# Cutting the first two tiles of three stages into pieces of six and two chunks, and sending four more quarters through block transposes and DRAM

**Profile.** How to read it: one execution, slowest core, us unless ns; L and a number is a source line. 1 busy time by engine, 2 the same in 40 slices (tenths; PEclk the granted TensorE clock), 3 DMA queues, 4 the chain that set the end, 5 groups by cost and what they waited for, 6 DMA issues and landing times.

```text
span 2196.2 us, 25752 instructions
## 1 busy us (share of the span) xinstructions
PE 2183.4 (99%) x9918; PEld 1811.5 (82%) x9918; DVE 1304.4 (59%) x1565; ACT 1028.1 (47%) x1241; POOL 142.7 (6%) x240
## 2 busy tenths in 40 slices
PE   9999999999999999999999999999999999999998
PEld 7888888887888888888888888888888888888887
DVE  5755656666455645546676878665555555554444
ACT  5544444443444444444544666454444444444443
POOL 0010101011000000000111100110001000100000
PEclk9999999999999999999999999999999999999999
DMA  8775656577754657667788756686777777776654
GB/s 298 215 228 176 204 170 212 184 228 223 216 164 149 209 179 230 199 206 284 234 256 250 230 183 200 195 246 211 212 211 225 220 211 211 229 233 195 193 193 154
DMA packets 228387, 464.70 MB, mean 212 GB/s; under 512 B 16312, under 2 KB 16576, under 8 KB 227392
## 3 DMA queue, kind: packets, MB, share of 16 engines
q1 hardware_dynamic: 212128, 409.00, 60.1%
q0 software_dynamic: 15712, 53.49, 8.1%
q10 hardware_dynamic: 448, 0.86, 0.1%
HBM read 437.59 MB, written 25.69 MB: 211 GB/s over the span
## 4 chain that ended last, share of the span: by engine, by line
PE 96%; DMA 2%; DVE 1%; ACT 0%; issue 0%; POOL 0%; SPq 0%; ACTq 0%; DVEq 0%
PE ps L1515 31%; PE ps L1517 30%; PE ps L1516 30%; DMA stage<-bounce 1%; PE ps L1406 1%; PE ps L1428 1%; PE ps L1375 1%; DMA bounce<-tmp 1%; DMA raw<-in_w_mem_kv 0%; DVE w_lo L886 0%; PE ps L1417 0%; DVE tmp L1047 0%; POOL stage L526 0%; ACT w_hi L580 0%; DVE stage L1042 0%
## 5 line engine op out<-in xcount | busy, mean ns | idle before, releaser
L886 DVE TENSOR_TENSOR w_lo<-raw,w_hi 128x1024 fp32r<-128x1024 f32 (+1 forms) x776 | 931.8, 1211 | 768.9 <-ACT w_hi L580 768.1
L580 ACT ACTIVATE w_hi<-raw 128x1024 fp32r<-128x1024 f32 (+1 forms) x776 | 810.9, 1050 | 917.6 <-PE ps L1517 841.8
L1515 PE MATMUL ps<-w_hi,xT_hi 128*128 128x512 f32 x1088 | 430.2, 395 | 1.2 <-DVE w_lo L886 1.2
L1517 PE MATMUL ps<-w_hi,xT_lo 128*128 128x512 f32 x1088 | 424.2, 390 | 0.0
L1516 PE MATMUL ps<-w_lo,xT_hi 128*128 128x512 f32 x1088 | 423.6, 389 | 0.0
L1515 PE MATMUL ps<-w_hi,u2T_hi 128*128 128x512 f32 x704 | 274.0, 389 | 0.0
L1517 PE MATMUL ps<-w_hi,u2T_lo 128*128 128x512 f32 x704 | 273.9, 389 | 0.0
L1516 PE MATMUL ps<-w_lo,u2T_hi 128*128 128x512 f32 x704 | 273.9, 389 | 0.0
L1515 PEld LDWEIGHTS ps<-w_hi,xT_hi 128*128 128x128 f32 x1088 | 204.3, 188 | 43.6 <-DVE w_lo L886 2.5
L1517 PEld LDWEIGHTS ps<-w_hi,xT_lo 128*128 128x128 f32 x1088 | 204.2, 188 | 43.4
L1516 PEld LDWEIGHTS ps<-w_lo,xT_hi 128*128 128x128 f32 x1088 | 204.5, 188 | 40.9
(11 more groups left out here) (267 smaller groups left out, 2255.9 us busy)
## 6 DMA issues: line engine op xcount, KB each, us to landing
raw<-in_w_in SPq DMA_DIRECT2D x368, 512.0 KB, 4.5
raw<-in_w_ffn_gate SPq DMA_DIRECT2D x88, 512.0 KB, 4.4
raw<-in_w_ffn_up SPq DMA_DIRECT2D x88, 512.0 KB, 4.5
raw<-in_w_ffn_down SPq DMA_DIRECT2D x88, 512.0 KB, 4.6
raw<-in_w_out SPq DMA_DIRECT2D x64, 512.0 KB, 4.9
bounce<-tmp POOLq DMA_DIRECT2D x41, 512.0 KB, 3.3
stage<-bounce POOLq DMA_DIRECT2D x164, 128.0 KB, 5.2
raw<-in_w_mem_kv SPq DMA_DIRECT2D x32, 512.0 KB, 5.5
```

The lines of the kernel that those rows point to most:

```text
L580: nc.scalar.activation(w_hi[:, s, 0:per], raw[:, s, 0:per], ACT.Copy).then_inc(hi_ready, 1)
L886: nc.vector.tensor_tensor(w_lo[:, s, 0:per], raw[:, s, 0:per], w_hi[:, s, 0:per].bitcast(F32), ALU.subtract)\
L1515: nc.tensor.matmul(bank(2 * par + t), x_hi, w_hi[:, s, k], start=first, stop=False)
L1517: ins = nc.tensor.matmul(bank(2 * par + t), x_lo, w_hi[:, s, k], start=False, stop=last)
```

**Old kernel.**

| what | before |
|---|---|
| time, median of 3 runs | 2197.05 us (2196.7 to 2197.06) |
| the profiled execution's own time | 2197.97 us |
| its span | 2196.2 us |
| TensorE (PE) busy | 2183.4 us, 99% |
| VectorE (DVE) busy | 1304.4 us, 59% |
| ScalarE (ACT) busy | 1028.1 us, 47% |
| 16 DMA engines | 464.70 MB, mean 212 GB/s |
| granted TensorE clock, share of full speed | 0.999 |
| first four chunks of the second input (1099.71 to 1110.60 us), a fourth of that | 2.72 us |
| one split, high part on ScalarE, low part on VectorE | 1.06 us, 1.23 us |
| high part and low part of a turned quarter, four operations each | 1.71 us, 1.67 us |

**Reference program.**

```python
# end of the first block
    x = x + jnp.einsum('bsd,de->bse', merged, w_out[layer])
    return rms_norm(x, norm_final_g)
...
# second block
    u = rmsnorm(h, ln1_w[l])
    proj = jnp.einsum('bsd,de->bse', u, w_in[l])
    lru_x, lru_g, q, k, v, ret_g = jnp.split(proj, SPLITS, axis=-1)
...
    h = h + jnp.einsum('bse,ed->bsd', y, w_out[l])
    u = rmsnorm(h, ln2_w[l])
    ff = jax.nn.silu(jnp.einsum('bsd,df->bsf', u, w_ffn_gate[l])) * jnp.einsum('bsd,df->bsf', u, w_ffn_up[l])
    h = h + jnp.einsum('bsf,fd->bsd', ff, w_ffn_down[l])
```

**Patch.** The first two tiles of `w_out`, of the second input and of the feed-forward are cut into pieces: six chunks of the first tile, six of the second, two of the first, two of the second. The last quarter of the merge, the last of `w_out` and the second and last of `w_out2` no longer go through TensorE's transposes but through block transposes and DRAM, so `through_stage` and what it selected is gone. The quarters of the first tiles of three pairs land in buffers of their own (`far_u`, `far_u2`) instead of `stage`. Posting and use move to other chunks (`post_at`, `job_at`, `late_at`), and the scaling of the second input is done in two halves at two chunks.

```diff
-            or kind[0] == "res" and kind[2] in {"u": (0, 1, 2), "u2": (0, 2), "out": ()}[kind[3]])
+            or kind[0] == "res" and kind[3] != "out")
...
+        far_u = at("far_u", [P, NT, NW], F32, 160)
+        far_u2 = at("far_u2", [P, NT, NW], F32, 176)
...
+        def cut(tile, par, a, b, follow):
+            return dict(tile, par=par, part=(a, b), follow=follow)
+
+        def cut_pair(tiles):
+
+
+            one, two, *rest = tiles
+            pieces = [cut(one, 0, 0, 6, True), dict(cut(two, 1, 0, 6, False), late_at=3), cut(one, 0, 6, 8, False),
+                      dict(cut(two, 1, 6, 8, False), behind=bool(rest))]
+            if rest:
+                rest[0].update(post_at=5, job_at=6)
+                rest[1].update(late_at=4, post_at=5, job_at=6)
+            return pieces + rest
+
+        def tiles_out():
+            return cut_pair(res_tiles(w_out, "m", x1, 0, what="u") + res_tiles(w_out, "m", x1, 1, what="u"))
+
+        def merge_last(n):
+            return dict(post=("mix", 1, "last", n), par=1)
 
         def late_in(tile, late):
 
 
+            if "late_at" in tile:
+                return tile["late_at"]
...
-                    cut(one, 0, 7, 8, False), cut(two, 1, 7, 8, False), three, four]
+                    cut(one, 0, 7, 8, False), dict(cut(two, 1, 7, 8, False), behind=True),
+                    dict(three, post_at=5, job_at=6), dict(four, late_at=4, post_at=5, job_at=6)]
...
+            carry(18, 18)
+            carry(19, 19, 2 * NT + 1, far_u)
+            carry(20, 22, 2 * NT + 2)
             norm_root(2, r_first)
             norm_root(3, R["u"]["r"])
-            carry(21, 21)
-            pool.wait_ge(h_made, 1)
+            carry(23, 23, to=far_u)
...
+            prev = merge_last(NG - 1)
+            tiles = tiles_out()
+            first_u = dict(tiles[2], late=False)
+            tail_hooks(tiles[:4], "act_hooks", {15: [lambda: post(first_u, 2)]})
+            tiles[4]["act_hooks"] = {2: [lambda: post_job(first_u, False)], 7: [lambda: use(first_u["post"], far_u)]}
+            prev = chain(tiles, prev)
             tiles = tiles_two()
-            tiles[4]["act_hooks"] = {7: [lambda: act.wait_ge(spilled, 16 * NT)]}
+            first_lx = dict(tiles[2], late=False)
+            tail_hooks(tiles[:4], "act_hooks", {15: [lambda: post(first_lx, 2)]})
+            tiles[4]["act_hooks"] = {7: [lambda: use(first_lx["post"], far_u)]}
+            tiles[6]["act_hooks"] = {7: [lambda: act.wait_ge(spilled, 16 * NT)]}
...
+            first_gate = dict(tiles[2], late=False)
+            tail_hooks(tiles, "act_hooks", {15: [lambda: post(first_gate, 2)]})
...
+                if bounced(kind) and prev.get("behind"):
+                    dve.wait_ge(b_out, 16 * (w.n["b"] + 1))
...
-                    if h == pos(tile, 5 if unit else 4 if prev and prev["post"][0] == "res" and bounced(prev["post"]) and prev["post"][3] == "u" else 3):
+                    if h == pos(tile, tile.get("post_at", 5 if unit else 4 if prev and prev["post"][0] == "res" and prev["post"][3] == "u" else 3)):
                         post(prev, h + 1)
...
-            def second_input():
-                for t in range(NT):
-                    ins = nc.vector.scalar_tensor_tensor(x1[:, t], x1[:, t], r_first[:, t:t + 1], g_row1[:, :], ALU.mult, ALU.mult)
-                ins.then_inc(h_made, 1)
+            def second_input(t):
+                nc.vector.scalar_tensor_tensor(x1[:, t], x1[:, t], r_first[:, t:t + 1], g_row1[:, :], ALU.mult, ALU.mult)\
+                    .then_inc(h_made, 1)
...
+            first_u = dict(tiles[2], late=False)
+
+            def turn_first_u():
+                dve.wait_ge(row_made, 1)
+                turn_blocks()
+
+            tail_hooks(tiles[:4], "dve_hooks", {
+                14: [lambda: dve.wait_ge(in_res, 16 * NT), lambda: dve.wait_ge(in_g1, 16)],
+                15: [lambda: post(first_u, 2, turn=False)]})
+            tiles[4]["dve_hooks"] = {0: [turn_first_u], 3: [lambda: post_job(first_u, False)], 7: [lambda: use(first_u["post"], far_u)]}
+            prev = chain(tiles, prev)
             tiles = tiles_two()
-            tiles[1]["dve_hooks"] = {1: [u_factors], 6: [second_input]}
+            first_lx = dict(tiles[2], late=False)
+            tail_hooks(tiles[:4], "dve_hooks", {
+                7: [u_factors], 11: [lambda: second_input(0)], 12: [lambda: second_input(1)],
+                15: [lambda: post(first_lx, 2, turn=False)]})
+            tiles[4]["dve_hooks"] = {0: [turn_blocks], 7: [lambda: use(first_lx["post"], far_u)]}
...
+            tail_hooks(tiles, "dve_hooks", {7: [lambda: last_factors("u2", 4)],
+                                           15: [lambda: post(first_gate, 2), lambda: dve.wait_ge(acc_free[0], w("a0"))]})
...
-                if through_stage(prev["post"]):
-                    pe.wait_ge(st_ready, w("st", 1))
-                    if w.n["j0"]:
-                        pe.wait_ge(tx_free[0], w("j0"))
-                    kind = prev["post"]
-                    src, c0 = (kind[1], kind[2] * QUAD) if kind[0] == "res" and kind[3] == "u2" else (stage, 0)
-                    transposes(lambda t, c: src[:, t, (c0 + c) * P:(c0 + c + 1) * P], 4 * NW, QUAD).then_inc(tx_done[0], 1)
-                w.count_job(prev)
...
-            for k in range(NG // 2):
-                tiles = res_tiles(w_out, "m", x1, k, what="u")
-                if k == 0:
-                    tiles[0]["need"] = {0: [lambda: pe.wait_ge(b_used, 17)], 6: [quads_ready]}
-                prev = chain(tiles, prev)
+            prev = merge_last(NG - 1)
+            tiles = tiles_out()
+            tiles[0]["need"] = {0: [lambda: pe.wait_ge(b_used, 17)]}
+            tiles[2]["need"] = {6: [lambda: pe.wait_ge(b_used, 18)]}
+            first_u = tiles[2]
+            tail_hooks(tiles[:4], "pe_hooks", {15: [lambda: post(first_u)]})
+            prev = chain(tiles, prev)
             tiles = tiles_two()
-            tiles[0]["need"] = {0: [lambda: pe.wait_ge(b_used, 19)], 4: [lambda: pe.wait_ge(b_used, 20)], 6: [quads_ready]}
+            tiles[0]["need"] = {0: [lambda: pe.wait_ge(b_used, 20)], 4: [lambda: pe.wait_ge(b_used, 21)]}
+            tiles[2]["need"] = {6: [lambda: pe.wait_ge(b_used, 22)]}
+            first_lx = tiles[2]
+            tail_hooks(tiles[:4], "pe_hooks", {15: [lambda: post(first_lx)]})
...
-            tiles[0]["need"] = {0: [quads_ready, lambda: pe.wait_ge(b_used, 29)], 4: [lambda: pe.wait_ge(b_used, 30)], 6: [quads_ready]}
+            tiles = cut_pair(tiles_ffn(0))
+            tiles[0]["need"] = {0: [lambda: pe.wait_ge(b_used, 32)], 4: [lambda: pe.wait_ge(b_used, 33)]}
+            tiles[2]["need"] = {6: [lambda: pe.wait_ge(b_used, 34)]}
+            first_gate = tiles[2]
+            tail_hooks(tiles, "pe_hooks", {15: [lambda: post(first_gate)]})
```

More of the change, by code:

```diff
@@ L51 @@
 class Walk:
[L57 removed]
+    NAMES = ("g", "a0", "a1", "z", "j0", "j1", "h0", "h1", "sq", "u", "link", "b", "bh")
     def __init__(self):
@@ L98, in count_post @@
     def count_post(self, prev):
-        kind = prev["post"]
-        if not through_stage(kind):
-            self.step(f"a{prev['par']}")
-        if kind[0] in ("silu", "ffg"):
+        self.step(f"a{prev['par']}")
+        if prev["post"][0] in ("silu", "ffg"):
             self.step("z")
-    def count_job(self, prev):
-        if through_stage(prev["post"]):
-            self.step("st", "j0", *(("h0",) if split_job(prev["post"]) else ()))
-def through_stage(kind):
-    return (kind[0] == "res" and kind[3] != "out" and not bounced(kind) or kind[0] == "mix" and kind[2] == "end")
 def bounced(kind):
     return (kind[0] in ("turn", "ffu") or kind[0] == "rope" or kind[0] == "mix" and kind[2] == "last"
-            or kind[0] == "res" and kind[2] in {"u": (0, 1, 2), "u2": (0, 2), "out": ()}[kind[3]])
+            or kind[0] == "res" and kind[3] != "out")
 def split_job(kind):
@@ L378, in tiles_two @@
                 out_[8 + n]["ret"] = n
-            return out_
+            return cut_pair(out_)
         def tiles_ffn(n):
@@ L513, in ret_root, with carry @@
                 nc.gpsimd.tensor_tensor(ret_rstd, ret_var, mneg_c[:, :], ALU.pow).then_inc(r_rstd, 1)
-            def carry(first, last, squares=0):
+            def carry(first, last, squares=0, to=stage):
                 for b in range(first - 1, last):
@@ L696, in post_job @@
                 if kind[0] == "res":
-                    if through_stage(kind):
-                        act.wait_ge(st_ready, w("st", 1))
-                    elif bounced(kind) and kind[3] == "u":
+                    if kind[3] == "u":
                         act.wait_ge(row_made, kind[2] + 1)
@@ L703, in post_job, with use @@
                     tile_squares(prev)
-                if kind[0] == "res" and through_stage(kind):
+                if bounced(kind) and prev.get("late", True):
+                    late.append((kind, unit))
+            late = []
```

(133 more changed lines are left out.)

71 lines of the change are left out of this document (19 added, 52 removed).

**Forecast.** TensorE, busy 99% of the span, was taken to bound the kernel: 2197.05 less 3.5 for transposes gives 2193.5, plus 1.7 of new waits gives 2195.2 us, range 2193.0 to 2198.5.

**Outcome.** Run time stayed within half a per cent, up by 0.49%.

| | before | changed |
|---|---|---|
| time, median | 2197.06 us (6 runs, 2195.32 to 2197.73) | 2208.00 us (6 runs, 2204.77 to 2210.97) |
| ratio | | 1.0049 (95% interval 1.0039 to 1.0059) |
| the profiled execution's own time | 2197.97 us | 2205.45 us |
| its span | 2196.2 us | 2203.5 us |
| `w_out`, first matmul to the next stage's first | 88.0 us | 89.1 us |

A forecast was written before the change was run, and what follows sets the result against it.

The forecast's parts named there:

- What goes away: On TensorE: four groups of eight transposes leave, each 0.87 us on the chain of waits, together 3.5 us.
- The last quarter of the second input: Posted at chunk 4, used at chunk 9: chunk 10 about a microsecond late, 1.2 us of new waits.
- the projections after it: At the projections following the second input: 0.5 us of new waits.
- the feed-forward pair: At the feed-forward input: one chunk more and no scaled copy, so no new waits.
- a latency of the last quarter: Trip through DRAM from block transpose's end to use: 13.1 us, about five chunks; the cut should give twelve.
- The strongest way to slower: Trips slowed by spill and weight traffic land two chunks late at two boundaries; blocked splits cost about 8 us; slower 0.10.

The follow-up runs named there:

- the feed-forward's part: Kernel before with only feed-forward tiles in pieces and the second and last quarters of `w_out2` by block transposes and DRAM: 2201.78 us, ratio 1.0020.
- this part alone: Kernel before with only the second input's first two tiles in pieces and the last `w_out` quarter by block transposes and DRAM: 2197.36 us, ratio 1.0000.

**Why the prediction was wrong.**

The forecast was 2195.2 us, no measurable change; the kernel took 2208.0 us, 0.49% more.

**The main cause.** A finished tile is a quarter of the next stage's input, and its trip is the block transpose, the store to DRAM, the loads back and the use. The trips are links of one chain. There is one DRAM buffer, so a quarter's store waits until the one ahead has landed; ScalarE and VectorE work in a fixed order, so the third quarter is turned only after the second has been used, and weight splits stand behind both. The change puts the second quarter's trip right behind the first one's, at `w_out` by the cut, at `w_out2` by sending the second quarter through DRAM at all; each later quarter comes late, and with it the splits behind it. With these two second quarters turned on TensorE and all cuts and other trips as changed, the time fell from 2208.0 to 2199.65 us, three quarters of the loss. Part by part: with only the cut of `w_out` and its trips the kernel took 2203.9 us, and 2198.5 us with its second quarter on TensorE; with only the feed-forward's part 2201.8 us, and 2196.3 us with the second quarter of `w_out2` on TensorE. The kernel before took 2197.5 us. In these runs the places in the program that belong to the second quarter's trip moved with it, in `w_out2` also the third quarter's; how much of the 5.45 us there is the trip and how much the place is not shown.

**What goes away: right.** Four groups of eight transposes at 0.87 us were counted, and they left TensorE. Where almost nothing came in for it, with the last quarter of `w_out2` alone sent through DRAM, the kernel was 1.1 us faster by the medians (ratio 0.9994, 0.9984 to 1.0003, so not clear of noise), about the 0.87 us of one group.

**The last quarter of the second input: right in size, in part by luck.** It was forecast to arrive just too late, to make chunk 10 late and to cost 1.2 us of waits there. With this part alone TensorE's matmuls start 0.66 and 0.52 us late at chunks 8 and 10, 1.2 us together, and the time is that of before (2197.36 us, ratio 1.0000). In the changed kernel, where TensorE came there later, it was 0.25 us.

**The step that failed.** The sum charged new waits to the last quarter of the second input (1.2 us) and to the projections after it (0.5 us), and for the feed-forward pair it said "so I take none there". It took the trip as a latency of the last quarter (13.1 us; to the use the trace has 13.0), and the second and third quarters as coming when they came before. But six chunks of the second tile now run before the last two of the first, so the first quarter of `w_out` is ready six chunks later, and its trip and the next follow back to back: 15.1 us each from the issue of the store to the use, the second one waiting 2.0 us for the buffer. In the profile the second quarter is used 5.3 us later than before, the third 5.4 us, and TensorE waits for the splits behind them: 1.1 us at chunk 30 of `w_out`, 1.0 and 1.8 us at chunks 4 and 5 of the second input. At `w_out2` the pieces were there before; what is new is a trip for the second quarter, with later places for the second and third: with it the third is turned 8.1 us ahead of the first feed-forward matmul, without it 15.8 us. TensorE then waited 3.0 us at chunk 4 (2.6 us in the changed kernel), and trip and places together cost 5.45 us in time.

**The strongest way to slower: right in place, wrong in cause and size.** It named late trips and blocked splits at two boundaries, but put them down to the spill and the weight traffic, for 8 us. The waits stand at chunk 30 of `w_out` and chunks 4 and 5 of the second input, ahead of the spill, and at chunk 4 of the feed-forward, and most of the loss goes with one trip less at each boundary. Traffic has a smaller share: the second quarter's store took 5.0 us to the issue of the loads back, against 3.4 before.

**What was not counted at all** is the clock. In the profiles of four of these kernels it was granted at half, 1.2 of 2.4 GHz, in a stretch close behind a wait of 1.8 to 3.0 us, and each time about 1.5 us were lost by the starts of the matmuls; after the wait of 2.6 us in the feed-forward of the changed kernel it stayed full.

**What stays open.** With both second quarters on TensorE 2.1 us over the kernel before remain, where 1.7 us less were to be had. The profile shows a wait of 1.8 us and the half clock at the start of `w_out`, with weights late beside the merge quarter's store, a place where the forecast also had nothing; no run took that store away alone in the changed kernel. The three parts add up to 10.6 us (6.4, -0.1 and 4.3), the whole is 10.9.

**What to carry to other kernels.**

Before a cut is made to give the last piece more time, write down when the first pieces become ready: finishing them later squeezes every hand-over behind them into less time. Where hand-overs share one buffer and one in-order engine, add up the whole ring (turn, store, load, use, next turn), not the latency of one pass: in the changed kernel one round took 22.4 us from the third quarter's turn to the fourth's (1092.73 to 1115.08 us), eight chunks of 2.72 us. And a transpose of 0.87 us on the bottleneck engine can be the cheaper way, if it takes one link out of such a ring: here it gave back 5.4 us at `w_out`.

**What the runs showed of the hardware.**

The granted TensorE clock read half (0.50 or 0.51) in stretches close behind waits of 1.77 us (changed kernel, 1118.80 to 1122.20 us), 1.82 us (`w_out` part alone, 1096.80 to 1100.20), 2.99 us (feed-forward part alone, 1488.38 to 1491.50) and 1.81 us (second quarters on TensorE, 1031.00 to 1034.40), with some eight matmuls at up to 0.43 us from start to start instead of 0.23. After a wait of 2.58 us in the changed kernel it stayed full:

```profile
1488.77:1492.00 3.23, 3.23 (x14) 2.68 (x15) 3.23 (x4) 0.68 (x1) 0.66 (x2) 1.00 0.92 280
```

So whether a wait of 2 to 3 us brings it about is not settled by its length alone. The Trainium skill gives 426.7 ns for 512 columns at the low clock (page "TensorE: Matmul & The Clock Gate", section "Wait — 56ns, not 53.3ns?"); the trace's 0.43 us agrees.

The store of 512 KB to DRAM took 3.5 to 5.6 us from its issue to the issue of the loads back, for the four quarters of `w_out` in the profile of the changed kernel (5.56 us from 1055.70, 5.02 from 1070.64, 3.86 from 1094.33 and 3.53 from 1116.68 us), with the DMA engines busy to 0.87, 0.88, 0.70 and 0.67 in these stretches. The merge quarter's took 7.71 us, from 1018.96 us, at a share of 1.01. The Trainium skill's fit for a transfer issued by GpSimd (page "DMA: Bandwidth & Descriptors", section "Anatomy of one DMA — SWDGE (gpsimd) path": 2.0 us plus bytes over 436 GB/s) would give 3.2 us, an estimate; the trace comes near it at the lowest of these shares (3.53 us at 0.67) and lies above it at the others.
